# Expert gates made in one pass of 64 blocks in the down stage instead of two passes over the down and the up stage

**Profiler page.** The page is one execution under the profiler, slowest core; times in us unless marked ns, Lnnn a source line. Parts: engine busy times, 40 slices in busy tenths (PEclk is TensorE's granted clock), DMA queues, the critical chain, the costliest instruction groups (busy, mean ns, idle before and its releaser), DMA issues.

```text
span 3663.5 us, 63845 instructions
## 1 busy us (share of the span) xinstructions
PE 3369.7 (92%) x21768; PEld 3001.6 (82%) x21768; DVE 1461.1 (40%) x2539; ACT 1489.2 (41%) x1951; POOL 2913.1 (80%) x2164
## 2 busy tenths in 40 slices
PE   7888899999999889997999899999997777999999
PEld 7777699999888668775889899999995555788887
DVE  6274122222100232454012910499997777211111
ACT  4733443333334444333343355433332222455554
POOL 6775888898899668982878988888874444899998
PEclk9998999999999999998999999999998777999999
DMA  5433445555555434441554455544443222455555
GB/s 202 150 127 122 166 167 181 181 182 183 189 191 194 174 121 166 168 152 61 184 178 173 143 179 183 177 162 160 160 160 115 86 92 86 160 192 192 194 193 179
DMA packets 159399, 588.30 MB, mean 161 GB/s; under 512 B 17840, under 2 KB 18096, under 8 KB 157904
## 3 DMA queue, kind: packets, MB, share of 16 engines
q1 hardware_dynamic: 156960, 570.50, 45.0%
q10 hardware_dynamic: 2352, 16.55, 1.3%
HBM read 582.78 MB, written 4.19 MB: 160 GB/s over the span
## 4 chain that ended last, share of the span: by engine, by line
PE 72%; DVE 9%; issue 3%; DVEq 1%; POOL 1%; ACT 1%; ACTq 0%; POOLq 0%
PE ps L1618 23%; PE ps L1620 23%; PE ps L1619 23%; DVE hot_j L1522 4%; PE ps L1681 3%; DVE hot_i L1521 3%; POOL lo L397 1%; PE ps L1676 1%; DVE hx L1152 0%; DVE hg_l L1556 0%; DVEq L1522 0%; DVEq L1521 0%; ACT xn L442 0%; PE ps L1737 0%; DVE at L1036 0%
## 5 line engine op out<-in xcount | busy, mean ns | idle before, releaser
L397 POOL TENSOR_TENSOR lo<-raw,hi 128x512 fp32r<-128x512 f32 x2160 | 2912.9, 1362 | 740.2 <-PE ps L1620 496.3
L424 ACT ACTIVATE hi<-raw 128x1024 fp32r<-128x1024 f32 x1080 | 1123.7, 1054 | 915.5 <-PE ps L1620 765.7
L1618 PE MATMUL ps<-xh,hi 128*128 128x256 f32 x4288 | 1225.3, 286 | 25.1 <-POOL lo L397 13.6
L1619 PE MATMUL ps<-xl,hi 128*128 128x256 f32 x4288 | 1214.5, 283 | 0.0
L1620 PE MATMUL ps<-xh,lo 128*128 128x256 f32 x4288 | 1214.3, 283 | 0.0
L1618 PEld LDWEIGHTS ps<-xh,hi 128*128 128x128 f32 x4288 | 823.9, 192 | 32.3 <-POOL lo L397 13.6
L1619 PEld LDWEIGHTS ps<-xl,hi 128*128 128x128 f32 x4288 | 824.2, 192 | 0.3
L1620 PEld LDWEIGHTS ps<-xh,lo 128*128 128x128 f32 x4288 | 824.0, 192 | 0.0
L1618 PE MATMUL ps<-hi,hg_h 128*128 128x512 f32 x1024 | 433.0, 423 | 46.3 <-DVE hg_l L1556 37.7
L1521 DVE TENSOR_SCALAR hot_i<-cons_sb,i_t 128x128 bf16<-128x128 f32 x512 | 319.0, 623 | 284.8 <-PE ps L1681 283.6
L1619 PE MATMUL ps<-lo,hg_h 128*128 128x512 f32 x1024 | 421.7, 412 | 0.0
(11 more groups left out here) (272 smaller groups left out, 2547.2 us busy)
## 6 DMA issues: line engine op xcount, KB each, us to landing
raw<-in_stream SPq DMA_DIRECT2D x1080, 512.0 KB, 3.2
gbc<-in_gains ACTq DMA_DIRECT2D x3, 1024.0 KB, 4.8
hx<-in_x SPq DMA_DIRECT2D x2, 1024.0 KB, 7.1
wg<-in_w_gates ACTq DMA_DIRECT2D x1, 2048.0 KB, 7.4
bias<-in_rpb ACTq DMA_DIRECT2D x1, 2048.0 KB, 7.9
w_pr<-in_w_proj ACTq DMA_DIRECT2D x1, 2048.0 KB, 7.8
spill<-hx ACTq DMA_DIRECT2D x1, 2048.0 KB, 7.5
hx_end<-spill ACTq DMA_DIRECT2D x1, 2048.0 KB, 8.0
```

Source lines behind the costliest of these rows:

```text
L397: nc.gpsimd.tensor_tensor(lo[:, k % 2, n], raw[:, k, n], hi[:, k, n].bitcast(F32), ALU.subtract)\
L424: nc.scalar.activation(hi[:, k, :], raw[:, k, :], ACT.Copy).then_inc(hi_done, 1)
L1618: M.matmul(out_ap, a[0], b[0], start=start, stop=False)
L1619: M.matmul(out_ap, a[0], b[1], start=False, stop=False)
```

**Old kernel.**

| what | value |
|---|---|
| time, median of 3 runs | 3667.76 us (3614.46 to 3668.05) |
| the profiled execution's own time | 3665.34 us |
| span of the profiled execution | 3663.5 us |
| mean granted TensorE clock | 0.957 |
| TensorE busy | 3369.7 us (92%) |
| GpSimd busy | 2913.1 us (80%) |
| VectorE busy | 1461.1 us (40%) |
| ScalarE busy | 1489.2 us (41%) |
| down stage, blocks with gates | about 2332 to 2747 us |
| up stage, pieces with gates | about 2748 to 3124 us |

**Reference program.**

```python
idx = jnp.take_along_axis(cand_i, best_pos, axis=-1)
gates = jax.nn.softmax(best_s, axis=-1)
...
u = expert_down[ib]
act = jax.nn.gelu(jnp.einsum('tkd,td->tk', u, xb).astype(f32))
vv = expert_up[ib]
return jnp.einsum('tk,tkd->td', (gb * act).astype(vv.dtype), vv)
```

**Change tried.** The gates of all 128 keys of a token are made at once. Beside each of the down blocks 48 to 111 the one-hots of four tokens are written, multiplied (twelve products of 128 columns) and applied. A token's gates reach the blocks of `gm` that are already there by a multiplication; for the blocks to come the bare gates are written into `gm`, and when such a block is done its gelu stays in PSUM for the tokens already gated, and VectorE multiplies it with the stored gates (`gate_block`). All loops over tokens in VectorE are written out. `iota` is read from a copy in PSUM, and the one-hots of the four tokens' `hot_i` are one instruction. The up stage has no gate work; before it, TensorE and ScalarE wait until the last block is gated.

```diff
-        hot_j = place("hot_j", [P, HOTS, 3, 64], hot_at + 3584 + 256 * HOTS, BF16)
+        hot_j = place("hot_j", [P, HOTS, 3, P], 3584 + 256 * HOTS, BF16)
...
+        GATE0 = 48
+        GROUPS = T // HOTS
+        iota_ps = ps[:, 7, 0:P]
+        def tokens_of(m):
+            return slice(HOTS * m, HOTS * m + HOTS)
+        def gated_before(j):
+            return HOTS * min(max(j - GATE0, 0), GROUPS)
...
             def expert_gelu(j, bank):
                 act.wait_ge(unit_used, j * 2 + after("peer_down", 2))
-                to = gm[:, j, :] if isinstance(j, int) else \
-                    gm[:, bass.ds(j, 1), :].rearrange("p a t -> p (a t)")
-                nc.scalar.activation(to, t_bank(bank), ACT.Gelu_apprx_tanh).then_inc(free_a, 1)
+                n = gated_before(j) if isinstance(j, int) else 0
+                if n:
+                    ins = nc.scalar.activation(ps[:, bank, 0:n], ps[:, bank, 0:n],
+                                               ACT.Gelu_apprx_tanh)
+                if n < T:
+                    to = gm[:, j, n:T] if isinstance(j, int) else \
+                        gm[:, bass.ds(j, 1), :].rearrange("p a t -> p (a t)")
+                    ins = nc.scalar.activation(to, ps[:, bank, n:T], ACT.Gelu_apprx_tanh)
+                ins.then_inc(free_a, 1)
-            with act.Fori(7, 16) as i:
+            with act.Fori(7, GATE0 // 4) as i:
                 gelu_rounds(i * 4, i * 2 + r0)
             act.wait_ge(routed, 1)
-            with act.Fori(16, 32) as i:
+            for i in range(GATE0 // 4, 32):
                 gelu_rounds(i * 4, i * 2 + r0)
...
-            act.wait_ge(gated_done, T // 8)
+            act.wait_ge(gated_done, GROUPS)
+            act.wait_ge(act_gated, 127 - GATE0)
             up_round(0, True)
-            with act.Fori(1, 16) as i:
-                up_round(i)
-            act.wait_ge(gated_done, T // 4)
-            with act.Fori(16, 32) as i:
+            with act.Fori(1, 32) as i:
                 up_round(i)
...
+            link(V.tensor_copy(iota_ps, iota))
             V.tensor_copy(i_t[:], ps[:, 4, 0:T])
...
-            def one_hots(g, i, n, first=False):
-                s = n % HOTS
-                if not first:
-                    dve.wait_ge(gmat_done, i * 16 + (g * T + n - (HOTS - 1)))
-                at_ = bass.ds(i * 16 + n, 1) if not isinstance(i, int) else \
-                    slice(i * 16 + n, i * 16 + n + 1)
-                V.tensor_scalar(hot_i[:, s, :], iota, i_t[:, at_], None, ALU.is_equal)
-                V.scalar_tensor_tensor(
-                    out=hot_j[:, s],
-                    in0=iota[:, g * 64:g * 64 + 64].unsqueeze(1).to_broadcast([P, 3, 64]),
-                    scalar=j_t[:, at_],
-                    in1=gate_t[:, at_, :].rearrange("p t c -> p (t c)").unsqueeze(2)
-                    .to_broadcast([P, 3, 64]), op0=ALU.is_equal, op1=ALU.mult)\
-                    .then_inc(hot_done, 1)
-            def gate(g, i, b):
-                dve.wait_ge(gmat_done, i * 16 + (g * T + 8 * b + 8))
-                first = i * 16 + 8 * b
-                tokens = bass.ds(first, 8) if not isinstance(i, int) else slice(first, first + 8)
-                v = gm[:, g * 64:g * 64 + 64, tokens].rearrange("p j t -> p t j")
-                V.tensor_tensor(v, ps[:, 4 + b, :].rearrange("p (t j) -> p t j", j=64), v,
-                                ALU.mult).then_inc(gated_done, 1)
-            def sixteen(g, i, first=False):
-                for n in range(16):
-                    if g == 1 and n % 4 == 0:
-                        hidden_lo(i * 4, n // 4)
-                    one_hots(g, i, n, first and n < HOTS)
-                    if n == 11:
-                        gate(g, i, 0)
-                    if n == 3 and not first:
-                        gate(g, i - 1, 1)
+            def one_hots(m):
+                if m:
+                    dve.wait_ge(gmat_done, m)
+                chain.inc(V.tensor_tensor(
+                    hot_i[:], iota_ps.unsqueeze(1).to_broadcast([P, HOTS, P]),
+                    i_t[:, tokens_of(m)].unsqueeze(2).to_broadcast([P, HOTS, P]), ALU.is_equal))
+                for n in range(HOTS):
+                    t = HOTS * m + n
+                    ins = V.scalar_tensor_tensor(
+                        out=hot_j[:, n], in0=iota_ps.unsqueeze(1).to_broadcast([P, 3, P]),
+                        scalar=j_t[:, t:t + 1],
+                        in1=gate_t[:, t, :].unsqueeze(2).to_broadcast([P, 3, P]),
+                        op0=ALU.is_equal, op1=ALU.mult)
+                ins.then_inc(hot_done, 1)
+            def gate_block(j):
+                n = gated_before(j)
+                dve.wait_ge(free_a, 72 + j)
+                dve.wait_ge(gated_done, n // HOTS)
+                V.tensor_tensor(gm[:, j, 0:n], ps[:, j % 4, 0:n], gm[:, j, 0:n], ALU.mult)\
+                    .then_inc(act_gated, 1)
+            def gate_tokens(m):
+                dve.wait_ge(gmat_done, m + 1)
+                j = GATE0 + m + 1
+                dve.wait_ge(free_a, 71 + j)
+                gates = ps[:, 4 + m % 2, :].rearrange("p (t j) -> p t j", j=P)
+                v = gm[:, 0:j, tokens_of(m)].rearrange("p j t -> p t j")
+                chain.inc(V.tensor_tensor(v, gates[:, :, 0:j], v, ALU.mult))
+                v = gm[:, j:NKEY, tokens_of(m)].rearrange("p j t -> p t j")
+                V.tensor_copy(v, gates[:, :, j:NKEY]).then_inc(gated_done, 1)
             def hidden_lo(p, k):
                 dve.wait_ge(hh_done, p + (k + 1))
-                j = (p + k) if isinstance(p, int) else None
-                h = gm[:, j, :] if j is not None else \
-                    gm[:, bass.ds(p + k, 1), :].rearrange("p a t -> p (a t)")
+                h = gm[:, bass.ds(p + k, 1), :].rearrange("p a t -> p (a t)")
                 V.tensor_tensor(hg_l[:, k, :], h, hg_h[:, k, :].bitcast(F32), ALU.subtract)\
                     .then_inc(hl_done, 1)
-            for n in range(HOTS):
-                one_hots(0, 0, n, True)
-            dve.wait_ge(free_a, 71 + 64)
-            for n in range(HOTS, 16):
-                one_hots(0, 0, n)
-                if n == 11:
-                    gate(0, 0, 0)
-            with dve.Fori(1, 16) as i:
-                sixteen(0, i)
-            gate(0, 15, 1)
-            dve.wait_ge(free_a, 71 + 128)
-            for n in range(16):
-                if n % 4 == 0:
-                    hidden_lo(0, n // 4)
-                one_hots(1, 0, n)
-                if n == 11:
-                    gate(1, 0, 0)
-            with dve.Fori(1, 16) as i:
-                sixteen(1, i)
-            gate(1, 15, 1)
-            with dve.Fori(16, 32) as i:
+            one_hots(0)
+            for m in range(GROUPS):
+                if m + 1 < GROUPS:
+                    one_hots(m + 1)
+                if m:
+                    gate_block(GATE0 + m)
+                gate_tokens(m)
+            for j in range(GATE0 + GROUPS, NKEY):
+                gate_block(j)
+            chain.wait()
+            with dve.Fori(0, 32) as i:
...
-            def down_blocks(i, after_block=None):
+            def down_blocks(i, after_block=None, before_block=None):
                 for j in range(4):
+                    if before_block:
+                        before_block(i, j)
                     pe.wait_ge(free_a, i * 4 + (71 + j - 3))
                     t_block(i * 2 + (r0 + j // 2), 2 * (j % 2), j)
                     if after_block:
@@ -2009,27 +2014,39 @@
                     ins = M.transpose(ps[:, 4 + k, tt * P:(tt + 1) * P],
                                       route[:, k, tt * P:(tt + 1) * P], ident)
             ins.then_inc(route_turned, 1)
-            with pe.Fori(8, 16) as i:
+            with pe.Fori(8, GATE0 // 4) as i:
                 down_blocks(i)
-            def gate_products(g, i, k, first=False):
-                for n in range(4 * k, 4 * k + 4):
-                    pe.wait_ge(hot_done, i * 16 + (g * T + n + 1))
-                    if n % 8 == 0 and not first:
-                        pe.wait_ge(gated_done, i * 2 + (32 * g + n // 8 - 1))
+            def gates_of(i, j):
+                m = i * 4 + (j - GATE0)
+                pe.wait_ge(hot_done, m + 1)
+                if not isinstance(m, int) or m >= 2:
+                    pe.wait_ge(gated_done, m - 1)
+                for n in range(HOTS):
                     for part in range(3):
-                        ins = plain(ps[:, 4 + n // 8, (n % 8) * 64:(n % 8 + 1) * 64],
-                                    hot_i[:, n % HOTS, :], hot_j[:, n % HOTS, part, :], part == 0,
-                                    part == 2)
-                    ins.then_inc(gmat_done, 1)
+                        ins = plain(ps[:, 4 + j % 2, n * P:(n + 1) * P], hot_i[:, n, :],
+                                    hot_j[:, n, part, :], part == 0, part == 2)
+                ins.then_inc(gmat_done, 1)
+            def bank_gated(i, j):
```

(36 more changed lines are left out.)

**Forecast.** TensorE, fed by GpSimd's lo pieces, was taken to set the pace, VectorE mattering only where TensorE waits for it. 3668 - 203 (up stage) + 13 (gated down blocks) + 2 (handover) = 3480 us, range 3445 to 3535 us.

**After the run.** Faster: a run takes 5.3% less time than it did.

The kernel after takes 3460.78 us (median of 10 runs, 3459.96 to 3463.29), the kernel before 3666.73 us (10 runs, 3614.46 to 3669.2): 206 us less, a ratio of 0.947 with a 95% interval of 0.943 to 0.951. The interval is that wide because two of the ten executions of the kernel before took 3614 and 3622 us and the others 3665 to 3669 us; why they fall into two groups isn't known.

What follows compares the result with a forecast made beforehand.

Steps and rivals of the forecast that it cites:

- 13 + 2 forecast: Ahead of the up stage: 13 us more for 64 gated down blocks, 2 us more for the handover between the stages.
- The up stage: First 64 up pieces: without gate work each falls from 5.88 to 2.71 us, 203 us less, all on the path.
- The one-hots held by GpSimd: First quarter of the up stage: a hot_j of 0.4 us takes 1.46 us beside a GpSimd subtract.
- VectorE keeps up in the down stage: Gated down blocks: VectorE's one-hots and gate work take at most 5.4 us a block, inside 6.7 us.
- The strongest rival: Gated down blocks: one-hots still held, 10.0 us a block, 224 us lost, about 3690 us; 0.04 for within 2%.
- The gated down blocks: 64 down blocks: wider products minus vanished VectorE wait, 0.2 us a block, 13 us more on the path.
- some VectorE wait that goes: Gated down blocks: VectorE wait that disappears, set against a quarter to a third of a microsecond; net 0.2 us a block.
- The handover: Between down and up stage: a microsecond or two more, since the last block is now gated there.
- the 0.82 us of the forecast: Down blocks before: twelve products of 64 columns cost 0.82 us, from 6.50 us with gate work and 5.68 us without.
- the 5.88 us a piece: First 64 up pieces before: 376 us in all, TensorE 75% busy, granted clock 0.79.

**Why the prediction was right, and where a term was off.**

The prediction was 3480 us (3445 to 3535 us), 188 us below the time before; measured were 3460.78 us, 206 us below. Direction, place and mechanism held. Of the 19 us between forecast and result 3 us lie in the up stage and 14 us ahead of it (13 + 2 forecast, 1.4 measured); the rest is the difference between medians and the two profiled executions.

**The up stage: forecast 203 us less, measured 206 us less.** This is the main cause of the gain. Beside its first 64 pieces VectorE had to write one-hots for TensorE, and TensorE waited for it, 90 us in the 360 us looked at, at a granted clock of 0.79: 64 pieces took 381 us. With the gates made in the down stage they take 175 us, 2.7 us each. The forecast took the pace of the later, ungated pieces and it came true. The 3 us more are mostly a second handover: before, ScalarE stopped behind the gated pieces until all of them were gated, and TensorE stood idle for 4.4 us; the forecast's stretch ended ahead of it.

**What the 206 us were made of.** With the one-hots of the up stage left out of the kernel before, and its products kept, the kernel took 3496.6 us: 171 us of the 206 hang on VectorE's one-hots (with the clock, which rose to 0.99 without them), 35 us on TensorE's own gate products there and on the handover. With only iota moved to PSUM, and the gates left in the up stage, it took 3534.5 us, 131 us less than before; with the new order but iota in SBUF 3518.0 us, 148 us less. The two parts of the change together give 206 us and not 279 us, because each alone already takes away most of the same wait.

**The one-hots held by GpSimd: forecast as the trouble of the up stage, and shown.** The instruction that writes 192 columns of hot_j took 0.41 us alone and 1.46 us beside a GpSimd subtract. Over the whole kernel before there is nothing between: 385 of the 512 took 0.40 to 0.42 us and 127 took 1.43 to 1.54 us, and 93% of the time of these long ones lay beside a subtract, 17% of that of the short ones. Reading iota from PSUM brought the mean of hot_j to 0.40 us in the kernel before, and going back to SBUF brought that of the new one, 384 columns, from 607 to 1253 ns.

The Trainium skill, SBUF — State Buffer, section "Who interferes with whom", says that a VectorE instruction with two SBUF inputs contends with a GpSimd instruction that reads SBUF, that one in a two-port mode, which tensor_scalar can enter, contends with GpSimd too, that whichever is issued first blocks the other until it is done, and that a VectorE instruction with at most one SBUF input outside those modes does not contend. The trace agrees for hot_j with two SBUF inputs (1.46 us) and for both from PSUM (0.40 and 0.34 us). It agrees for hot_i as tensor_scalar from SBUF as well (1.20 to 1.31 us against 0.27 us), though the mode it ran in isn't seen in a trace.

**VectorE keeps up in the down stage: held.** Forecast were at most 5.4 us a block, inside 6.7 us; it was busy 65% of a block of 6.49 us, 4.2 us, and TensorE waited for nothing. The strongest rival, that the one-hots are held although iota is in PSUM, with about 3690 us, fell: hot_j took 0.61 us in all 256 cases. Even with iota in SBUF, where they are held, the price was 57 us and not the 224 us feared, since only some of them meet a subtract: 160 of the 256 hot_j were held, and a block's work took VectorE 7.06 us and not 10.0 us.

**The gated down blocks: forecast 13 us more, measured 1.4 us more for all that lies ahead of the up stage.** This is the step that was mis-sized. It was "a quarter to a third of a microsecond per block" for the wider products, less "some VectorE wait that goes". The first half was right: with products of 64 columns in the kernel after a block took 6.20 us instead of 6.49 us, 0.29 us, or 64 x 0.29 = 19 us. The second half was taken as 0.1 us a block and is 0.28 us: with iota in PSUM alone, the kernel before was 18 us shorter in its down stage. TensorE was 98% busy there, and that figure read as if VectorE hardly cost anything; but a gated block took 6.48 us on average and an undisturbed one 6.20 us. The two terms cancel, so the down stage cost nearly nothing. The same reading put a block without gates at 5.68 us, from a count over a window whose edges cut blocks; the distance of two gelus says 5.76 us, and twelve products of 64 columns cost 6.20 - 5.76 = 0.44 us and not the 0.82 us of the forecast, which held VectorE's waits as well.

**The handover: forecast a microsecond or two more, measured less.** From the last gelu of the down stage to the first product of the up stage it was 4.6 us before and 3.9 us after; the kernel before also had a last gate operation there, and a longer one.

**What the prediction did not speak of: the clock.** It quoted 0.79 and counted its cost inside the 5.88 us a piece, which was enough for the sum. With three idle products in each gated piece the kernel before took 3617.4 us instead of 3667.7 us, at a clock of 0.94 to 0.96 there, and with six 3629.2 us, at 0.99 to 1.00. A count in the trace of the kernel before gives the same size: 261 of the 768 products of 512 columns in those pieces took 0.43 us and not 0.23 us, 52 us together, an estimate. So some 50 of the 206 us were TensorE's clock, which fell where it waited. The size is rough: with three products four of the ten executions gained only some 15 us, and with six the one-hots were also held a little less. How the rest of the 171 us splits between the wait as such and the clock stays open; it wasn't tried.

**What to carry to other kernels.**

Side work that another engine needs belongs beside the stage whose pace leaves room for it, and the room is to be read per step (VectorE's busy time in a block against the block's time), not from the kernel's average. Where GpSimd streams, keep one operand of VectorE's small operations in PSUM: that one line was worth 131 us here. A wait of TensorE can cost more than its length: here the granted clock was 0.79 where it waited and 1.00 where it did not. A window's granted clock beside its idle time shows when.

**What was unexpected in the hardware.**

- More work made the kernel faster: 64 x 3 products of 512 columns, whose results nobody reads, took 50 us off the median. In the kernel before, products of the same kind took 0.43 us and 0.23 us within one piece, in the chain of waits (start us, duration us), behind a wait of TensorE:

```profile
3007.31 0.42 DVE hg_l L1556
3007.77 0.79 PE ps L1618
3008.56 0.43 PE ps L1619
3008.99 0.43 PE ps L1620
...
3011.10 0.24 PE ps L1619
3011.34 0.23 PE ps L1620
```

  The chip was at the lower of its two levels, 1.2 GHz, in the first of these and back at 2.4 GHz in the last; 0.79 is the mean of the stretch. The engine had just waited, 1.2 us for `hg_l` and 1.6 us for hot_j before that.

- Who is held by whom can turn over with nothing changed in the two instructions. In the ungated up pieces before, VectorE's `hg_l` (two SBUF inputs) took 64.79/151 = 0.43 us and a GpSimd subtract 400/295 = 1.36 us (3200 to 3600 us); in the kernel after it is 177.79/188 = 0.95 us and 479.38/369 = 1.30 us (2900 to 3400 us), and with the kernel after's gate products narrowed to 64 columns, far ahead of this stage, 31.02/73 = 0.42 us and 200/148 = 1.35 us again (3200 to 3400 us). A piece takes 2.71 us in the kernels before and after, so it costs nothing here, and what turns the order of the two wasn't looked into.
